# An MLP seam on one core: an operand split ahead of the last squares, two banks taken between the last sums, one block asked for ahead of a store

## The chip, the cores and the metric

One Trainium2 chip, of which one core is used. The metric is the device time of one execution in microseconds (us). Every number below is of one program, profiled once and timed in three further runs.

## The reference

Two layers of a streaming encoder on 1024 tokens of width 1024, all in fp32. Each layer has a mixer (gated MLP and sparse attention in layer 0, banded attention in layer 1) and then this feed-forward part, which is all that the change touches:

```
def sqrelu_mlp(xn, w1, w2):
    return jnp.square(jax.nn.relu(xn @ w1)) @ w2
...
    f = sqrelu_mlp(rms_norm(h, g[2]), ffn_w1[i], ffn_w2[i])
    h = h + rms_norm(f, g[3])
```

`w1` is 1024 x 4096 and `w2` 4096 x 1024.

## The kernel before

**Products in splits.** An fp32 operand is split in a high part (a copy rounded to fp32r, made on ScalarE) and a low part (the raw value less the high part). A product of two operands is three matmuls: high by high, high by low, low by high. The low parts of the hidden layer's blocks are made on VectorE, those of the weights on GpSimd.

**Seven products for eight.** Both products of the MLP run in a scheme with seven block products in place of eight, so sums of blocks are made ahead of and behind the matmuls. The first product ("up") runs in rounds of 14 block products k = 0 to 13, seven for an even row block (p = 0) and seven for an odd one (p = 1), on PSUM banks 0 to 3. There are `LOOPS` = 6 looped rounds and a last one that is written out (`last=True`). In each half of a round the VectorE function `pair` adds and subtracts the banks into the buffer h_even or h_odd (in the last round h_end): seven operations that read a bank (L2413 to L2429), then four sums of SBUF with SBUF (L2431, L2433, L2435, L2437), whose results and squared blocks SyncE stores to h_operand_scratch in DRAM (`store_pair`, L836, two transfers). ScalarE applies relu and square in place (`squares_of`, L1804 and L1807).

**The second product ("down").** It has 28 block products z = 0 to 27, in four groups g of seven. Each needs a block of the hidden layer, loaded from h_operand_scratch (`load_h`, L851, 1 MB), and a block of w2 or a sum of such (`load_w`, L858, two transfers of 512 KB for each of four blocks). ScalarE makes both high parts in `down_high` (L1772 for the weights, L1759 for the hidden block), GpSimd the low part of the weights (`down_low`, L1284) and, between these, the four sums of weight blocks of a group (`down_sum`, L1290); VectorE makes the low part of the hidden block (`h_low`, L2384). On TensorE a down product is four quarters q of 12 matmuls, one quarter for each of PSUM banks 4 to 7, so quarter q of product z waits until `take(z - 1, q)` on VectorE has emptied its bank (L2452 copies, L2454 adds; one or two operations of 128x512).

**The seam.** What stands between the last up product (k = 13) and the first down products is ordered by hand in each engine's program. All matmuls have line 463. Every engine runs its queue in order:

- VectorE: in the last half round `h_low(0)` stands between L2421 and L2426. Then come L2429, the four sums, `h_low(1)`, and the loop of takes: take(0,0), take(0,1), h_low(2), take(0,2), take(0,3), take(1,0), and so on with one h_low after the second take of each product.
- ScalarE: `down_high(0)` stands ahead of the last squares (blocks 3, 0 and 2), `down_high(1)` and all others behind them. For z = 1 it makes the weights' part first, which waits for block (0,2) of w2 and for the end of k = 13 (its destination is the buffer of an up operand), then the hidden block's part.
- SyncE: store of the even half (after its sums), `load_h(0)` (after k = 8 has ended), `load_w(0,1)`, `load_w(0,2)`, then, after k = 11 and after the even store has landed (its buffer is written over), `load_h(1)`, `load_w(0,3)`, `load_h(2)`, then the store of the last odd half, then `load_h(3)` once z = 0 has ended.
- GpSimd: low part for z = 0, for z = 1, sum 0 (needs blocks (0,1) and (0,3)), low part for z = 2 (after its high part, made of sum 0), sum 1, low 3, sum 2, low 4, sum 3, low 5, low 6.

Of the kernel before, what the change touches and what calls it, by code (L numbers as in the profile page):

```python
# [22 lines left out]
ALU = mybir.AluOpType  # L23
# [104 lines left out]
def program(nc, x, rel_bias, norm_g, gain_cols, w1, w2, w_in, w_out, w_s, b_s, ln_g, ln_b,  # L128
# [60 lines left out]
    acc = at("acc", [P, NB, D], F32, D0 + 32 * K)  # L189
# [483 lines left out]
    def h_stores(lay, p, n):  # L673

        return 1 + 224 * lay + n
# [144 lines left out]
    def sp_ffn(sp, lay, L):  # L820
# [11 lines left out]
        def store_pair(p, pair, last=False):  # L832

            for blocks in range(2):
                lo_, hi_ = (0, 4) if blocks == 0 else (4, 7)
                sp.dma_start(hopd[lay, pair, lo_:hi_].rearrange("o k r t -> r (o k) t"),  # L836
                             h_buffer(p, last)[blocks][:]).then_inc(h_sp[p], 16)
# [8 lines left out]
        def load_h(z):  # L846

            g, r = PRODUCTS[z]
            products_done(sp, L, z - 3)
            n = pairs_of(g)  # L850
            sp.dma_start(h_split(z, 1, raw=True), hopd[lay, 4 * g:4 * g + n, H_BLOCK[r]].rearrange("k r t -> r k t")).then_inc(h2_ld[z % 3], 16)  # L851
# [17 lines left out]
        sp.wait_ge(h0_mv, 64 * lay + 32)  # L869
        sp_gains(sp, L["stage"] + 1)  # L870
        load_w(0, 0)
        sp.wait_ge(h_ok, sums + 52)
        store_pair(0, slice(12, 13))
        sp.wait_ge(a_full, up_group(L, 14 * LOOPS + 9))
        for p in range(2):
            sp.wait_ge(h_sp[p], h_stores(lay, p, 64))
        load_h(0)
        sp.wait_ge(w1_lo, lows + 98)
        load_w(0, 1)
        sp.wait_ge(a_full, up_group(L, 14 * LOOPS + 10))  # L880
# [843 lines left out]
    def act_ffn(act, L, xn_raw):  # L1724

        sn = L["stage"]

        lay = L["lay"]
        sums, splits, loads = 56 * lay, 98 * lay, 224 * lay

        def relu(j, th):
            f = first_pos(sn, j, th)
            act.wait_ge(a_full, f + 1)
            dst = (last_rows if th else first_rows)[:, j, :]
            nc.scalar.activation(dst, ps[:, f % 4, :], ACT.Relu).then_inc(a_free, 1)
            act.wait_ge(a_free, f + 1)
            nc.scalar.activation(dst, dst, ACT.Square).then_inc(x_hi, 1)

        def x_sum_high(count, k):

            act.wait_ge(x_ok, 12 * lay + count)
            for e in range(2):
                nc.scalar.activation(xsum_hi[k][:, 2 * e:2 * e + 2, :], xsum[:, k, 2 * e:2 * e + 2, :], ACT.Copy).then_inc(x_hi, 1)

        def up_high(k, i, first=False):
            p, o = divmod(k, 7)
            if o < 2 or o == 6:
                act.wait_ge(w1_ld[p], loads + 32 + 32 * i)
            else:
                act.wait_ge(w1_sum, sums + 4 * p + {2: 2, 3: 1, 4: 3, 5: 4}[o] + 8 * i)  # L1750
            act.wait_ge(a_full, w1_slot_free(L, k, first) + 14 * i)
            nc.scalar.activation(w1_split(L, k, 0), w1_operand(L, k), ACT.Copy).then_inc(w1_hi, 1)  # L1752

        def down_high(z):
            g, r = PRODUCTS[z]

            def h_high():
                act.wait_ge(h2_ld[z % 3], 16 * hop_loads(lay, z))
                nc.scalar.activation(h_split(z, 0), h_split(z, 1, raw=True), ACT.Copy).then_inc(h2_hi, 1)  # L1759

            if z > 1:
                h_high()
            if r in W_SUM:
                act.wait_ge(w2_sum, 16 * lay + 4 * g + W_SUM[r])
            else:
                act.wait_ge(w2_ld[W_BLOCK[r]], w_loads(lay, g))
            if z == 0:
                act.wait_ge(a_full, up_group(L, 14 * LOOPS + 9))
            elif z < 3:
                act.wait_ge(a_full, up_group(L, 14 * LOOPS + 14))  # L1770
            products_done(act, L, z - 3)
            nc.scalar.activation(w_split2(z, 0), w_operand2(z), ACT.Copy).then_inc(w2_hi, 1)  # L1772
            if z < 2:
                h_high()

        for j in range(4):
            relu(j, 0)
        for kt in range(KT):
            f = trans_pos(sn, 1, kt)
            act.wait_ge(a_full, f + 1)  # L1780
            nc.scalar.activation(xt[:, 1, 0, kt, :], ps[:, f % 4, :], ACT.Identity,
                                 scale=gcol[:, sn, kt:kt + 1]).then_inc(a_hi, 1)
        xn_raw(sn, 1, 3)
        act.wait_ge(h_st, 128 * sn)
        relu(0, 1)
        x_sum_high(6, 2)
        x_sum_high(8, 0)
        relu(1, 1)
        up_high(0, 0, True)
        up_high(1, 0, True)  # L1790
        x_sum_high(10, 3)
        x_sum_high(12, 1)
        relu(2, 1)
        up_high(2, 0, True)
        up_high(3, 0, True)
        relu(3, 1)
        for k in range(4, 7):
            up_high(k, 0, True)

        def squares_of(p, o, blocks, i, last=False):  # L1800
            act.wait_ge(a_free, up_group(L, 7 * p + o) + 1 + 14 * i)
            n = 112 * lay + 8 * p + {1: 0, 5: 2, 6: 6}[o]
            for j in blocks:
                nc.scalar.activation(h_block(p, j, last), h_block(p, j, last), ACT.Relu).then_inc(h_sq, 1)  # L1804
            for m, j in enumerate(blocks):
                act.wait_ge(h_sq, n + m + 1 + 16 * i)
                nc.scalar.activation(h_block(p, j, last), h_block(p, j, last), ACT.Square).then_inc(h_sq, 1)  # L1807

        def round_(i, last=False):
            for o in range(14):  # L1810
                if o < 7:
                    up_high(7 + o, i)
                elif not last:
                    up_high(o - 7, i + 1)
                if o % 7 == 1:
                    squares_of(o // 7, 1, (1,), i, last)
                if last and o == 12:
                    down_high(0)
                if o % 7 == 5:
                    squares_of(o // 7, 5, (3, 0), i, last)  # L1820
                if o % 7 == 6:
                    squares_of(o // 7, 6, (2,), i, last)

        with act.Fori(0, LOOPS, 1) as i:
            round_(i)
        round_(LOOPS, True)
        for z in range(1, len(PRODUCTS)):
            down_high(z)
            if z == 9:
                act.wait_ge(h0_mv, 64 * (lay + 1))  # L1830
                for u in range(4):
                    nc.scalar.activation(hid[:, u, 0, :], hid_raw[:, u, 1, :], ACT.Copy).then_inc(w2_hi, 1)
            if z == 23:
                products_done(act, L, 20)
                for n in range(L["tf"] + 4, L["tf"] + 8):
                    split_hi(act, n)
# [516 lines left out]
    def dve_ffn(dve, L, xn_low, link):  # L2353
# [3 lines left out]
        lay = L["lay"]  # L2357
# [24 lines left out]
        def h_low(z):  # L2382
            dve.wait_ge(h2_hi, 28 * lay + z + 1)
            nc.vector.tensor_tensor(h_split(z, 1), h_split(z, 1, raw=True), h_split(z, 0).bitcast(F32),  # L2384
                                    ALU.subtract).then_inc(h2_lo, 1)

        def pair(p, i, bank0, last=False):

            b = [h_block(p, j, last) for j in range(7)]
# [9 lines left out]
            def squared(n):  # L2399
                dve.wait_ge(h_sq, 112 * lay + 8 * p + n + 16 * i)  # L2400
# [26 lines left out]
            nc.vector.tensor_tensor(b[0], b[0], o5, ALU.add).then_inc(a_free, 1)  # L2427
            m6 = m(6)
            nc.vector.tensor_tensor(b[2], b[2], m6, ALU.subtract).then_inc(a_free, 1)  # L2429
            squared(6)  # L2430
            nc.vector.tensor_tensor(b[0], b[1], b[0], ALU.subtract).then_inc(h_ok, 1)  # L2431
            sum_to(1)
# [2 lines left out]
            nc.vector.tensor_tensor(b[5], b[4], b[1], ALU.add).then_inc(h_ok, 1)  # L2435
            squared(8)
            nc.vector.tensor_tensor(b[6], b[4], b[2], ALU.subtract).then_inc(h_ok, 1)  # L2437

        def take(z, q):

            g, r = PRODUCTS[z]
            f = L["bf"] + 4 * z + q
            dve.wait_ge(b_full, f + 1)
            if z:
                dve.wait_ge(b_free, f - 3)
            if z == 0 and q == 0:
                dve.wait_ge(h_sp[1], h_stores(lay, 1, 192))
            o = ps[:, 4 + f % 4, :]
            for th, half in QUARTERS[r]:
                e = acc[:, 4 * th + q, half * 512:(half + 1) * 512]  # L2450
                if g == 0 and (r, th, half) in FIRST_TAKE:
                    last = nc.vector.tensor_copy(e, o)  # L2452
                else:
                    last = nc.vector.tensor_tensor(e, e, o, ALU.add)  # L2454
            last.then_inc(b_free, 1)

        xn_low(sn, 1, 0, KT)
        dve.wait_ge(a_free, trans_pos(sn, 1, 3) + 1)
# [17 lines left out]
                    pair(p, i2 * 2 + e_, bank0 + 14 * e_)  # L2476
        for p in range(2):
            pair(p, LOOPS, bank0 + 14 * LOOPS, last=True)
        h_low(1)
        for z in range(len(PRODUCTS)):  # L2480
            for q in range(4):
                take(z, q)
                if q == 1 and z + 2 < len(PRODUCTS):
                    h_low(z + 2)
        dve.wait_ge(b_free, L["bf"] + 112)
        c22 = acc[:, 4:8, 512:1024]
# [442 lines left out]
```

## Time and profile before

| | us |
|---|---|
| median of three runs | 2560.14 |
| lowest and highest | 2557.98, 2561.67 |
| the profiled execution's own time | 2559.28 |
| its span, first to last instruction | 2557.5 |
| TensorE busy in the span | 2420.0 (95%) |
| VectorE, ScalarE, GpSimd busy | 1696.1, 1184.8, 1465.2 |

The profile gives every instruction's start and duration on its engine and, where an engine sat idle, whose end it seems to have waited for. Times in the rows are us from the start of the span, durations of one instruction us or ns as the view says. The seam occurs twice: near 1225 us (layer 0) and near 2226 us (layer 1). A duration of VectorE or GpSimd can hold time in which the instruction was issued but could not go on.

### The profile page before, as it was taken

What the parts mean: (1) busy time and instruction counts of PE and PEld (TensorE: products, weight loads), DVE (VectorE), ACT (ScalarE), POOL (GpSimd) and SP (SyncE); (2) the same over time, 40 slices, a digit from 0 to 9 for tenths busy, and PEclk for the clock granted to TensorE, in tenths of its full rate; (3) what the DMA queues carried; (4) which work ended last, traced back from release to release, by engine and by line L of the source; (5) the groups of instructions that cost most, each with busy time, mean ns of one, the idle gap of its engine ahead of it and who ended that gap; (6) DMA issues with size and microseconds to landing.
All of it is one profiled execution on the core that took longest, in us unless ns stands there. A gap on an engine that the chain in (4) does not pass through costs nothing.

```text
span 2557.5 us, 34064 instructions
## 1 busy us (share of the span) xinstructions
PE 2420.0 (95%) x11680; PEld 1990.3 (78%) x11680; DVE 1696.1 (66%) x2857; ACT 1184.8 (46%) x2025; POOL 1465.2 (57%) x819
## 2 busy tenths in 40 slices
PE   7899999898997999999999999988899999999997
PEld 6689888776775878888788887867677888878886
DVE  5469998667774596555765676176668656566676
ACT  5443533656654374444443335265556444434331
POOL 2111678645553139877778632457715887578951
PEclk9999999899999999999999999989999999999999
DMA  5380644643555624555744444655553554754343
GB/s 150 64 128 26 139 104 138 221 115 88 153 141 178 209 67 141 169 146 166 246 137 163 148 151 124 155 147 139 126 181 99 154 162 135 249 189 146 115 140 132
DMA packets 323428, 369.64 MB, mean 145 GB/s; under 512 B 13826, under 2 KB 221730, under 8 KB 320980
## 3 DMA queue, kind: packets, MB, share of 16 engines
q1 hardware_dynamic: 314660, 351.95, 47.0%
q10 hardware_dynamic: 8352, 15.21, 2.0%
q8 instruction: 83, 1.36, 0.2%
q0 software_dynamic: 272, 0.62, 0.1%
q14 instruction: 61, 0.50, 0.1%
HBM read 237.18 MB, written 130.55 MB: 144 GB/s over the span
## 4 chain that ended last, share of the span: by engine, by line
PE 77%; POOL 6%; DVE 6%; DMA 4%; issue 4%; ACT 3%; SPq 1%; POOLq 0%; DVEq 0%; ACTq 0%
PE ps L463 74%; PE ps L2656 2%; POOL attn_out L1228 1%; POOL attn_out_split L1230 1%; DMA cat_scratch<-attn_out_split 1%; ACT relu_scores L1492 1%; POOL w_split L418 1%; DVE masks L2056 1%; DMA h_operand_raw<-h_operand_scratch 1%; POOL attn_out_split L1226 1%; POOL attn_out_low L1223 1%; DVE logits L2190 1%; DMA hidden<-cat_scratch 1%; DVE acc L1889 1%; DVE probs_T L2225 1%
## 5 line engine op out<-in xcount | busy, mean ns | idle before, releaser
L463 PE MATMUL ps<-xn_T,w_split 128*128 128x512 f32 (+1 forms) x2928 | 676.5, 390 | 6.5 <-ACT x_sums L1375 5.7
L463 PEld LDWEIGHTS ps<-xn_T,w_split 128*128 128x128 f32 (+1 forms) x2928 | 546.2, 187 | 124.5 <-issue 5.0
L418 POOL TENSOR_TENSOR w_split<-w_raw,w_split 128x1024 fp32r<-128x1024 f32 x80 | 195.3, 2451 | 489.0 <-ACT w_split L411 488.6
L463 PE MATMUL ps<-w_operand,h_operand 128*128 128x512 f32 x2016 | 461.7, 391 | 11.5 <-DVE acc L2452 7.6
L463 PEld LDWEIGHTS ps<-w_operand,h_operand 128*128 128x128 f32 x2016 | 379.9, 189 | 93.3 <-issue 10.7
L1252 POOL TENSOR_TENSOR w_split<-w_raw,w_split 128x512 fp32r<-128x512 f32 x168 | 241.7, 1450 | 105.1 <-ACT w_split L1752 103.6
L463 PE MATMUL ps<-x_sums_high,w_split 128*128 128x512 f32 x896 | 284.7, 389 | 0.0
L1284 POOL TENSOR_TENSOR w_operand<-w_block,w_operand 128x2048 fp32r<-128x2048 f32 x42 | 206.4, 4914 | 111.6 <-ACT w_operand L1772 111.6
L2454 DVE TENSOR_TENSOR acc<-acc,ps 128x512 f32<-128x512 f32 x288 | 185.6, 681 | 127.1 <-PE ps L463 127.0
L463 PE MATMUL ps<-w_split,hidden 128*128 128x512 f32 x960 | 226.7, 397 | 20.7 <-POOL w_split L418 11.9
L463 PEld LDWEIGHTS ps<-w_split,hidden 128*128 128x128 f32 x960 | 183.6, 192 | 61.2 <-issue 11.0
L1759 ACT ACTIVATE h_operand<-h_operand_raw 128x2048 fp32r<-128x2048 f32 (+1 forms) x56 | 95.3, 1702 | 266.7 <-DMA h_operand_raw<-h_operand_scratch 266.7
L2384 DVE TENSOR_TENSOR h_operand<-h_operand_raw,h_operand 128x2048 fp32r<-128x2048 f32 (+1 forms) x56 | 165.0, 2946 | 56.2 <-ACT h_operand L1759 56.0
L463 PEld LDWEIGHTS ps<-x_sums_high,w_split 128*128 128x128 f32 x896 | 168.2, 188 | 34.8
L1752 ACT ACTIVATE w_split<-w_raw 128x512 fp32r<-128x512 f32 x168 | 104.8, 629 | 167.5 <-PE ps L463 163.9
L463 PE MATMUL ps<-x_sums_low,w_split 128*128 128x512 f32 x448 | 174.3, 389 | 0.0
L2076 DVE TENSOR_SCALAR_CACHE_REDUCE sel_flag<-masks,sel_bound 128x1024 uint8<-128x1024 f32 (+2 forms) x192 | 169.0, 942 | 1.1
L463 PE MATMUL ps<-w_split,unit_tile 128*128 128x512 f32 x576 | 158.3, 406 | 5.4 <-issue 4.8
L1656 ACT ACTIVATE probs_T<-ps 128x512 fp32r<-128x512 f32 x144 | 83.3, 593 | 118.3 <-PE ps L2656 115.7
L1338 ACT ACTIVATE junk<-acc 128x1024 f32<-128x1024 f32 x60 | 63.4, 1057 | 154.3 <-DVE acc L2351 134.7
L1290 POOL TENSOR_TENSOR w_block<-w_block,w_block 128x2048 f32<-128x2048 f32 x24 | 129.2, 5384 | 0.0
L2225 DVE TENSOR_TENSOR probs_T<-ps,probs_T 128x512 fp32r<-128x512 f32 x144 | 98.0, 687 | 45.4 <-ACT probs_T L1656 44.4
(279 smaller groups left out, 4248.8 us busy)
## 6 DMA issues: line engine op xcount, KB each, us to landing
h_operand_raw<-h_operand_scratch SPq DMA_DIRECT2D x42, 1024.0 KB, 5.4
w_raw<-in_w SPq DMA_DIRECT2D x72, 512.0 KB, 8.1
w_block<-in_w SPq DMA_DIRECT2D x48, 512.0 KB, 6.0
q_scratch<-q_split SPq DMA_DIRECT2D x128, 128.0 KB, 2.6
cat_scratch<-attn_out_split SPq DMA_DIRECT2D x128, 128.0 KB, 2.6
w_raw<-in_w_in SPq DMA_DIRECT2D x30, 512.0 KB, 5.3
q_tile<-q_scratch ACTq DMA_DIRECT2D x58, 256.0 KB, 2.8
h_operand_scratch<-h_even SPq DMA_DIRECT2D x14, 1024.0 KB, 4.4
```

The lines of the kernel that those rows point to most:

```text
L418: nc.gpsimd.tensor_tensor(whl[:, n0 % 4, 1, :], wraw[:, n0 % 4, :], whl[:, n0 % 4, 0, :].bitcast(F32), ALU.subtract).then_inc(w_lo, 1)
L463: return nc.tensor.matmul(out_ap, stat, mov, start=start, stop=stop)
L1252: nc.gpsimd.tensor_tensor(w1_split(L, k, 1), w1_operand(L, k), w1_split(L, k, 0).bitcast(F32), ALU.subtract).then_inc(w1_lo, 1)
L1284: nc.gpsimd.tensor_tensor(w_split2(z, 1), w_operand2(z), w_split2(z, 0).bitcast(F32), ALU.subtract).then_inc(w2_lo, 1)
L1290: nc.gpsimd.tensor_tensor(dst, x, y, op).then_inc(w2_sum, 1)
L1656: nc.scalar.activation(pT[:, x % 4, 0, :], ps[:, 4 + y % 2, :], ACT.Copy).then_inc(c_hi, 1)
L1752: nc.scalar.activation(w1_split(L, k, 0), w1_operand(L, k), ACT.Copy).then_inc(w1_hi, 1)
L1759: nc.scalar.activation(h_split(z, 0), h_split(z, 1, raw=True), ACT.Copy).then_inc(h2_hi, 1)
L2076: return tick(nc.vector.tensor_scalar(flag[:, n % 2, 0:(picks[k] + 1) * P], row(picks[k]), bound[:, k:k + 1].bitcast(F32), None, op, ALU.a ...
L2225: nc.vector.tensor_tensor(pT[:, x % 4, 1, :], ps[:, 4 + y % 2, :], pT[:, x % 4, 0, :].bitcast(F32), ALU.subtract).then_inc(c_free, 1)
L2384: nc.vector.tensor_tensor(h_split(z, 1), h_split(z, 1, raw=True), h_split(z, 0).bitcast(F32), ALU.subtract).then_inc(h2_lo, 1)
L2454: last = nc.vector.tensor_tensor(e, e, o, ALU.add)
```

## The change

Four edits. `down_high(1)` moves on ScalarE from behind the last squares to just ahead of them (behind `down_high(0)`). On VectorE `take(0,0)`, `h_low(1)` and `take(0,1)` move to stand right behind L2429, ahead of the four last sums; the function `take` is defined earlier for that, with the same text. `h_low(2)` moves by one take, so that it stands behind take(0,2) instead of behind take(0,1). On SyncE the wait for the even sums and the store of the even half move behind `load_h(0)`, which still waits for the end of k = 8.

```diff
         load_w(0, 0)
-        sp.wait_ge(h_ok, sums + 52)
-        store_pair(0, slice(12, 13))
         sp.wait_ge(a_full, up_group(L, 14 * LOOPS + 9))
         for p in range(2):
             sp.wait_ge(h_sp[p], h_stores(lay, p, 64))
         load_h(0)
+        sp.wait_ge(h_ok, sums + 52)
+        store_pair(0, slice(12, 13))
...
                 if last and o == 12:
                     down_high(0)
+                    down_high(1)
                 if o % 7 == 5:
                     squares_of(o // 7, 5, (3, 0), i, last)
...
-        for z in range(1, len(PRODUCTS)):
+        for z in range(2, len(PRODUCTS)):
             down_high(z)
...
             nc.vector.tensor_tensor(b[2], b[2], m6, ALU.subtract).then_inc(a_free, 1)
+            if last and p:
+                take(0, 0)
+                h_low(1)
+                take(0, 1)
             squared(6)
...
-        h_low(1)
         for z in range(len(PRODUCTS)):
-            for q in range(4):
+            for q in range(2 if z == 0 else 0, 4):
                 take(z, q)
-                if q == 1 and z + 2 < len(PRODUCTS):
+                if q == (1 if z else 2) and z + 2 < len(PRODUCTS):
                     h_low(z + 2)
```

## Rows read from the trace of the kernel before

**Rows 1.** TensorE's waits over the whole span: total us, times, longest.
```profile
PE ps L463 <- DVE acc L2452: 7.6, 3, 3.4
```

**Rows 2.** Timeline, TensorE, layer 0: start, us, what, [idle before, releaser].
```profile
1225.25 11.18 PE L463 MATMUL ps<-w_operand,h_operand 128*128 128x512 f32 x48 [0.77 <-DVE h_operand L2384]
1239.81 220.68 PE L463 MATMUL ps<-w_operand,h_operand 128*128 128x512 f32 x960 [3.38 <-DVE acc L2452]
1460.32 38.28 PE L463 MATMUL ps<-w_operand_last,h_operand 128*128 128x512 f32 x168
```

**Rows 3.** Timeline, TensorE, layer 1.
```profile
2226.18 11.17 PE L463 MATMUL ps<-w_operand,h_operand 128*128 128x512 f32 x48 [0.77 <-DVE h_operand L2384]
...
2288.26 174.33 PE L463 MATMUL ps<-w_operand,h_operand 128*128 128x512 f32 x768 [2.06 <-issue]
```

**Rows 4.** Stretches after the first gap, layer 0, then layer 1: busy, granted clock, DMA.
```profile
1242.00:1243.00 1.00, 1.00 (x4) 0.50 0.00 0
...
2242.00:2243.00 1.00, 1.00 (x6) 1.00 0.16 61
```

**Rows 5.** Timeline, VectorE, layer 0.
```profile
1207.03 1.68 DVE L2433 TENSOR_TENSOR h_even_sums<-h_even 128x512 f32<-128x512 f32 x1
...
1222.27 2.92 DVE L2384 TENSOR_TENSOR h_operand<-h_operand_raw,h_operand 128x2048 fp32r<-128x2048 f32 x1 [2.51 <-ACT h_operand L1759]
...
1228.65 0.69 DVE L2431 TENSOR_TENSOR h_end<-h_end 128x512 f32<-128x512 f32 x1 [1.66 <-ACT h_end L1807]
...
1230.71 0.68 DVE L2437 TENSOR_TENSOR h_end_sums<-h_end_sums,h_end 128x512 f32<-128x512 f32 x1
1233.45 5.01 DVE L2384 TENSOR_TENSOR h_operand<-h_operand_raw,h_operand 128x2048 fp32r<-128x2048 f32 x1 [2.05 <-ACT h_operand L1759]
1238.39 2.47 DVE L2452 COPY acc<-ps 128x512 f32<-128x512 f32 x4
```

**Rows 6.** Timeline, GpSimd, layer 0; the last row is of layer 1.
```profile
1206.87 1.30 POOL L1252 TENSOR_TENSOR w_split<-w_raw,w_split 128x512 fp32r<-128x512 f32 x1 [2.05 <-ACT w_split L1752]
1218.43 4.62 POOL L1284 TENSOR_TENSOR w_operand<-w_block,w_operand 128x2048 fp32r<-128x2048 f32 x1 [10.27 <-ACT w_operand L1772]
1231.69 4.62 POOL L1284 TENSOR_TENSOR w_operand<-w_block,w_operand 128x2048 fp32r<-128x2048 f32 x1 [8.64 <-ACT w_operand L1772]
1236.27 6.59 POOL L1290 TENSOR_TENSOR w_block<-w_block,w_block 128x2048 f32<-128x2048 f32 x1
...
1260.66 4.61 POOL L1290 TENSOR_TENSOR w_block<-w_block,w_block 128x2048 f32<-128x2048 f32 x1
...
2283.60 4.57 POOL L1284 TENSOR_TENSOR w_operand<-w_block,w_operand 128x2048 fp32r<-128x2048 f32 x1 [2.03 <-ACT w_operand L1772]
```

**Rows 7.** Timeline, ScalarE, layer 0.
```profile
1216.45 1.90 ACT L1772 ACTIVATE w_operand<-w_block 128x2048 fp32r<-128x2048 f32 x1
...
1226.42 1.16 ACT L1804 ACTIVATE h_end<-h_end 128x512 f32<-128x512 f32 x2 [4.18 <-DVE h_end L2427]
...
1229.71 1.90 ACT L1772 ACTIVATE w_operand<-w_block 128x2048 fp32r<-128x2048 f32 x1
1231.52 1.90 ACT L1759 ACTIVATE h_operand<-h_operand_raw 128x2048 fp32r<-128x2048 f32 x1
...
1242.90 1.91 ACT L1772 ACTIVATE w_operand<-w_block 128x2048 fp32r<-128x2048 f32 x1 [5.76 <-POOL w_block L1290]
```

**Rows 8.** Timeline, SyncE's DMA issues, layer 0: start of the issue and its duration.
```profile
1211.12 1.02 SPq L851 DMA_DIRECT2D h_operand_raw<-h_operand_scratch  x1
...
1219.07 0.37 SPq L851 DMA_DIRECT2D h_operand_raw<-h_operand_scratch  x1
```

**Rows 9.** DMA, three issues: loads at 1211.12, near 1215.7 and at 1219.07; us to landing.
```profile
h_operand_raw<-h_operand_scratch SPq DMA_DIRECT2D x1, 1024.0 KB, 9.2
...
w_block<-in_w SPq DMA_DIRECT2D x1, 512.0 KB, 11.4
...
h_operand_raw<-h_operand_scratch SPq DMA_DIRECT2D x1, 1024.0 KB, 10.8
```

More of the change, by code:

```diff
@@ L2385, in h_low, with take @@
                                     ALU.subtract).then_inc(h2_lo, 1)
+        def take(z, q):
+            g, r = PRODUCTS[z]
+            f = L["bf"] + 4 * z + q
+            dve.wait_ge(b_full, f + 1)
+            if z:
+                dve.wait_ge(b_free, f - 3)
+            if z == 0 and q == 0:
+                dve.wait_ge(h_sp[1], h_stores(lay, 1, 192))
+            o = ps[:, 4 + f % 4, :]
+            for th, half in QUARTERS[r]:
+                e = acc[:, 4 * th + q, half * 512:(half + 1) * 512]
+                if g == 0 and (r, th, half) in FIRST_TAKE:
+                    last = nc.vector.tensor_copy(e, o)
+                else:
+                    last = nc.vector.tensor_tensor(e, e, o, ALU.add)
+            last.then_inc(b_free, 1)
         def pair(p, i, bank0, last=False):
@@ L2437, in pair @@
             nc.vector.tensor_tensor(b[6], b[4], b[2], ALU.subtract).then_inc(h_ok, 1)
[L2439 to L2455, printed above, removed]
         xn_low(sn, 1, 0, KT)
```

## The prediction, made before the changed kernel was run

> **What bounds the kernel now.** I read the page first: TensorE is busy 95% of the span, so only TensorE's idle time and its clock can give anything back. Its waits [rows 1] name the ones that the change is aimed at: it stood 7.6 us, three times, for VectorE's copies out of a bank. The timelines of TensorE place them [rows 2, 3]: 3.38 us ahead of down product z = 1 in layer 0, and in layer 1 two that make up the other 4.2 us (one about as long, one short). Before z = 0 there are 0.77 us in each layer for its low part. So the whole seam holds about 9 us of idle time in two layers. Then the reader should see two differences. In layer 0 the granted clock after the gap is 0.50, that is 1.2 GHz; in layer 1, after as long a gap, it is 1.00 [rows 4]. And in layer 1 TensorE waits once more, 2.06 us ahead of z = 5 at 2288.26, though the releaser is not named: GpSimd's low part for z = 5 ends at 2283.60 + 4.57 = 2288.17 [rows 3, 6]. In layer 0 all runs without a gap from 1239.81 to the end of the stage, so z = 5 starts 16 products before z = 21: 1460.32 - 16 x 10.885 = 1286.2 (10.885 us a product: the 174.33 us of 768 matmuls from 2288.26, less the 0.16 by which a last one outlasts its slot, over 16). In layer 0's time (layer 1 less 0.93, the difference of the two starts of z = 0) layer 1's z = 5 starts at 1287.3. From there on TensorE is never idle in the stage, so I compare the two kernels by the start of z = 5.
>
> **A lock that the rows show.** GpSimd's low part for z = 1 runs 1231.69 to 1236.31. VectorE's h_low(1) is issued at 1233.45 and ends at 1238.46, 2.15 after it. GpSimd's sum 0 is issued at 1236.27 and takes 6.59, where sum 2 takes 4.61: it ends 4.4 after h_low(1) [rows 5, 6]. So each stands still while the other has its turn. The same with z = 0: GpSimd ends at 1223.05, h_low(0) 2.14 later. A small sum is no exception: L2433 issued at 1207.03, behind a GpSimd operation that ends at 1208.17, ends at 1208.71, 1.68 us in place of 0.69 [rows 5, 6]. Four copies out of PSUM take 2.47 under sum 0 [rows 5, 6], so the takes are free of it.
> The Trainium skill (SBUF — State Buffer, SBUF: two separate sides) says this as a rule: VectorE with two SBUF inputs and GpSimd share one port pair, held for the whole instruction, and the other one fully blocks. The trace agrees: 2.15 and 2.14 us after the release. If the port were shared by bandwidth instead, the sums moved by this change would cost their own 2.7 us and the change would gain.
>
> **Load asked for ahead of the store.** load_h(0) waits for k = 8 either way (1210.9) and lands about 1216 instead of 1220.3 [rows 8, 9] (5 us is my estimate: 9.2 behind 1.8 MB of store). ScalarE makes the weights' part until 1218.35 [rows 7], then h_high(0) until 1220.2, so h_low(0) is issued 2 us earlier. It gains nothing: GpSimd's low part for z = 0 has the port until 1223.05 [rows 6], and h_low(0) ends at 1225.2 as before. Below nothing isn't possible, as the matmuls of k = 13 end at 1224.5; above 0.77 neither. I take 0. What it costs: the DMA engines, which the store's two issues set going about 1 us ahead of 1211.12, start 0.9 later, and everything behind is queued in order, so block (0,2) of w2 lands at 1228.0 for 1227.1 (about 1215.7 + 11.4) and the hidden block of z = 1 at 1230.8 for 1229.9 (1219.07 + 10.8) [rows 8, 9].
>
> **z = 1 split ahead of the squares.** ScalarE: the weights' part 1228.0 to 1229.9, the hidden part as soon as it has landed, 1230.8 to 1232.7; that is only 0.7 earlier than before (1231.52 + 1.90 [rows 7]), as the DMA sets it. GpSimd's low part for z = 1: 1230.0 to 1234.6 (before 1236.3). The squares are queued behind ScalarE's wait for the DMA: 1232.7 to 1236.1 (they took 1226.42 to 1229.8 [rows 7]).
>
> **Banks ahead of the sums.** L2429 ends at 1227.0 (L2431 at 1228.65 less 1.66 idle [rows 5]); take(0,0) 1228.3 to 1229.5; h_low(1) is issued at 1232.8, gets the port at 1234.6, ends at 1236.75; take(0,1) ends at 1238.0. Quarter 0 of z = 1 starts at 1236.9 where it was 1239.81: 2.9 us gained in each layer, the gap down to 0.6.
>
> **Where it is given back.** GpSimd's sum 0 takes the port at 1236.75 and has it for 4.6, until E = 1241.35. The four sums now stand here, and L2431 is blocked until E. They end at E + 2.6 = 1243.95 (0.54 after a release as with L2433, then 2.05 as in [rows 5], 1228.65 to 1231.39). Only then take(0,2), to 1245.2. Quarters 0 and 1 end at 1242.3, so quarter 2 waits 3.0 us. GpSimd's low part for z = 2 can start at E + 2.02 (ScalarE 1.91 from E + 0.04 [rows 7], handed over 0.08 later), waits for L2437 and has the port until 1248.5. h_low(2) is issued at 1245.2 and ends at 1250.65; take(0,3), now behind it, at 1251.9. Quarter 3 could go at 1248.1 and starts at 1252.05: 3.95 us more. z = 1 ends at 1254.8; before 1253.5 in layer 0 (1286.2 less three products), slow clock included, and 1251.7 in layer 1.
> The moved sums also hold the last odd store, at 1243.95 for 1231.4, and load_h(3) behind it on SyncE's queue. It is issued some 1.0 later and lands 9.2 after that [rows 9], at 1254.1. ScalarE's two parts for z = 3 end at 1257.9, h_low(3) has the port to 1258.3, GpSimd's low 3 ends at 1262.9. Then as in layer 1 now: sum 2 blocked by h_low(4), 6.67; ScalarE 2.03; low 4, 4.6: 1276.2 (TensorE is ready for z = 4 at 1276.6); sum 3 6.67; ScalarE 2.03; low 5, 4.6: z = 5 starts at 1289.6. That is 3.4 later in layer 0 and 2.3 in layer 1: **+5.7 us**.
>
> **Bounds of what isn't shown.** (a) If h_low(4) is issued after low 3 has ended (by my times it makes it by 0.45 us), sum 2 goes first and takes 4.61 as in layer 0 now [rows 6]; z = 5 then starts at 1287.8, and the total is +2.1. (b) Whether the clock falls: it did once in two gaps of 3.4, which cost 3 us, 13 matmuls at twice 0.227. Two gaps of 3.0 and 3.95 a layer now stand close together. With the fall TensorE itself is last, z = 5 at 1290.4, total up to +7.3; without any, and GpSimd early, z = 5 follows z = 1 by 32.65: +1.4. The mean over (a) and (b) lies near +5.6, and I take it. The profiled time 2559.28 + 5.6 = 2564.9; the median is 0.86 above that execution, so 2565.7.
>
> **Rivals.**
> - Nothing is given back (faster). TensorE gains 2.9 twice: 2560.1 - 5.8 = 2554.3. It needs L2431 to L2437 not to stand behind sum 0, and the chain of low 3 to low 5 not to be last. For it: the waits [rows 1] ask for just this. Against it: L2433's 1.68 us, and z = 5 of layer 1 hangs on GpSimd already. It decides at 1238.0: if sum 0 hasn't started then (block (0,3) landed late) the sums go first.
> - The gain and the loss cancel: sum 0 starts late, or load_h(3) lands soon after its store, and z = 5 starts within 1 us of now in either layer: 2559 to 2562, 2560.5.
> - GpSimd beats L2437 to the port. L2437 is issued at E + 1.9, low 2 at E + 2.02. If it loses, it stands 4.6 more, and with it take(0,2), the store and load_h(3): z = 5 at 1294, 7 to 8 us a layer, 2575.
>
> **How the numbers follow.** The order as worked out has 0.60, with 2561 to 2568 as its own range; cancelling 0.20; nothing given back 0.10; L2437 beaten 0.10. A change under 0.2% (5.1 us) is about what can't be told from none. Of the first case six in ten lie above that. Slower: 0.36 + 0.10 = 0.46. Same: 0.24 + 0.20 = 0.44. Faster: 0.10. The range leaves out the last case and most of the gaining one: 2557 to 2571.
>
> **What would show it.** h_low(0) issued near 1220 and about 5 us long, z = 0 started at the same time as before; the gap ahead of z = 1 under 1 us; L2431 as long as 3 us or more; two gaps of 3 to 4 us inside z = 1, ahead of quarters 2 and 3; load_h(3) issued near 1245; z = 5 started 1 to 4 us later. I would be wrong if L2431 lasts 0.7, if the hidden block of z = 1 lands before 1229 or after 1233 (sum 0 would then go ahead of h_low(1)), or if TensorE has no gap inside z = 1.

## The result, and the profile after

The changed kernel takes 2564.70 us (median of 16 runs, 2560.65 to 2567.51) against 2560.12 us before (16 runs, 2557.73 to 2563.82): 4.6 us more, ratio 1.0017, 95% interval 1.0011 to 1.0024. The profiled execution took 2565.25 us with a span of 2563.5.

TensorE's waits for a bank copy over the whole span (total us, times, longest) answer to [rows 1]:

```profile
PE ps L463 <- DVE acc L2401: 9.1, 4, 2.5
```

Two waits in each layer now stand where three stood in all, and their total is larger. The timeline of TensorE, layer 0 and then layer 1, shows where (start us, us, what, [idle before, releaser]; here and below a long last row ends where its view ends, not where TensorE stops; w_operand_last starts with z = 21); it answers to [rows 2, 3]:

```profile
1225.92 11.22 PE L463 MATMUL ps<-w_operand,h_operand 128*128 128x512 f32 x48 [0.77 <-DVE h_operand L2385]
1238.01 5.74 PE L463 MATMUL ps<-w_operand,h_operand 128*128 128x512 f32 x24 [0.87 <-DVE h_operand L2385]
1246.28 4.61 PE L463 MATMUL ps<-w_operand,h_operand 128*128 128x512 f32 x12 [2.54 <-DVE acc L2401]
1252.83 39.55 PE L463 MATMUL ps<-w_operand,h_operand 128*128 128x512 f32 x166 [1.95 <-DVE acc L2401]
...
1464.03 36.20 PE L463 MATMUL ps<-w_operand_last,h_operand 128*128 128x512 f32 x159
...
2230.55 11.17 PE L463 MATMUL ps<-w_operand,h_operand 128*128 128x512 f32 x48 [0.77 <-DVE h_operand L2385]
2242.42 5.76 PE L463 MATMUL ps<-w_operand,h_operand 128*128 128x512 f32 x24 [0.69 <-DVE h_operand L2385]
2250.71 4.44 PE L463 MATMUL ps<-w_operand,h_operand 128*128 128x512 f32 x12 [2.54 <-DVE acc L2401]
2257.26 36.12 PE L463 MATMUL ps<-w_operand,h_operand 128*128 128x512 f32 x151 [2.11 <-DVE acc L2401]
...
2468.43 38.28 PE L463 MATMUL ps<-w_operand_last,h_operand 128*128 128x512 f32 x168
```

The gap ahead of z = 0 is the same 0.77. z = 1 starts 12.1 us after z = 0 instead of 14.6; then TensorE stands twice, ahead of quarters 2 and 3. The 12 matmuls of quarter 2 take 4.61 us, where 12 at full clock take 2.9. VectorE, layer 0, answers to [rows 5] (L2385 is h_low, L2401 a take, L2454 to L2460 the four last sums):

```profile
1220.87 5.00 DVE L2385 TENSOR_TENSOR h_operand<-h_operand_raw,h_operand 128x2048 fp32r<-128x2048 f32 x1 [0.43 <-ACT h_operand L1759]
...
1233.85 4.11 DVE L2385 TENSOR_TENSOR h_operand<-h_operand_raw,h_operand 128x2048 fp32r<-128x2048 f32 x1 [3.54 <-ACT h_operand L1759]
1237.88 1.27 DVE L2401 COPY acc<-ps 128x512 f32<-128x512 f32 x2
1239.08 3.90 DVE L2454 TENSOR_TENSOR h_end<-h_end 128x512 f32<-128x512 f32 x1
...
1244.34 0.69 DVE L2460 TENSOR_TENSOR h_end_sums<-h_end_sums,h_end 128x512 f32<-128x512 f32 x1
1244.94 1.28 DVE L2401 COPY acc<-ps 128x512 f32<-128x512 f32 x2
1246.14 5.44 DVE L2385 TENSOR_TENSOR h_operand<-h_operand_raw,h_operand 128x2048 fp32r<-128x2048 f32 x1
...
1264.49 5.89 DVE L2385 TENSOR_TENSOR h_operand<-h_operand_raw,h_operand 128x2048 fp32r<-128x2048 f32 x1 [0.24 <-ACT h_operand L1759]
```

GpSimd in the same stretch answers to [rows 6]:

```profile
1219.11 4.61 POOL L1284 TENSOR_TENSOR w_operand<-w_block,w_operand 128x2048 fp32r<-128x2048 f32 x1 [10.27 <-ACT w_operand L1772]
...
1235.76 6.66 POOL L1290 TENSOR_TENSOR w_block<-w_block,w_block 128x2048 f32<-128x2048 f32 x1
1244.45 4.98 POOL L1284 TENSOR_TENSOR w_operand<-w_block,w_operand 128x2048 fp32r<-128x2048 f32 x1 [2.03 <-ACT w_operand L1772]
...
1263.63 4.59 POOL L1290 TENSOR_TENSOR w_block<-w_block,w_block 128x2048 f32<-128x2048 f32 x1
...
1274.84 4.61 POOL L1290 TENSOR_TENSOR w_block<-w_block,w_block 128x2048 f32<-128x2048 f32 x1
1281.48 4.62 POOL L1284 TENSOR_TENSOR w_operand<-w_block,w_operand 128x2048 fp32r<-128x2048 f32 x1 [2.03 <-ACT w_operand L1772]
```

Read the two together. h_low(0) is issued 2 us sooner and lasts 5.00, until 2.15 after GpSimd's 1223.72. L2454 lasts 3.90 and ends 0.56 after sum 0 (1242.42): the four sums stand behind sum 0 at the port. Only then comes take(0,2), and behind h_low(2), 5.44 long, take(0,3). The granted clock of layer 0 inside quarter 2 and inside z = 2 (busy, matmuls, clock, DMA share, GB/s) answers to [rows 4]:

```profile
1247.00:1248.00 1.00, 1.00 (x4) 0.50 1.03 385
1254.00:1255.00 1.00, 1.00 (x4) 0.50 0.36 137
```

It is 1.2 GHz after each of the two gaps, and in layer 1 too. To compare kernels I take, in each profiled execution, the time from the start of z = 0 to the start of z = 21. Before it is 235.07 us in layer 0 (1460.32 - 1225.25) and 236.25 in layer 1; after, 238.11 (1464.03 - 1225.92) and 237.88. The sum is 4.67 more, close to the 4.6 by which the medians differ. The two profiled executions differ by 5.97 in all, so 1.3 us of that lies outside the seams.

### The profile page after: what moved, and what is told of

Read it like the earlier page. It is cut to its first block, busy times and chain, and to the rows that moved or that the text cites. A ratio compares the mean times of both kernels' runs of the same rounds, so it can differ in the third digit from the quotient of the medians.

```text
span 2563.5 us, 34064 instructions
## 1 busy us (share of the span) xinstructions
PE 2425.8 (95%) x11680; PEld 1995.4 (78%) x11680; DVE 1711.0 (67%) x2857; ACT 1185.3 (46%) x2025; POOL 1460.6 (57%) x819
## 4 chain that ended last, share of the span: by engine, by line
PE 77%; DVE 7%; POOL 6%; DMA 4%; ACT 3%; issue 3%; SPq 0%; POOLq 0%; DVEq 0%; ACTq 0%
PE ps L463 74%; PE ps L2660 2%; POOL attn_out L1228 1%; POOL attn_out_split L1230 1%; DMA cat_scratch<-attn_out_split 1%; DMA h_operand_scratch<-h_even_sums 1%; ACT relu_scores L1492 1%; POOL w_split L418 1%; DVE masks L2057 1%; DMA h_operand_raw<-h_operand_scratch 1%; POOL attn_out_split L1226 1%; DVE h_operand L2385 1%; POOL attn_out_low L1223 1%; DVE logits L2191 1%; DVE probs_T L2226 1%
## 5 line engine op out<-in xcount | busy, mean ns | idle before, releaser
L463 PE MATMUL ps<-w_split,hidden 128*128 128x512 f32 x960 | 226.6, 397 | 20.7 <-POOL w_split L418 11.9
L2385 DVE TENSOR_TENSOR h_operand<-h_operand_raw,h_operand 128x2048 fp32r<-128x2048 f32 (+1 forms) x56 | 173.8, 3104 | 47.3 <-ACT h_operand L1759 47.1
L463 PE MATMUL ps<-k_split,q_tile 128*128 128x192 f32 (+4 forms) x592 | 121.3, 330 | 3.2 <-DVE row_min_all L2206 2.5
```

Source lines behind the costliest of these rows:

```text
L463: return nc.tensor.matmul(out_ap, stat, mov, start=start, stop=stop)
```

## The experiments

All were timed in turns with the kernel before. "Seam" is the sum of the two distances just named, less the 471.32 of before; "median" is less the median of before in the same comparison. Every "seam" is from one profiled execution.

| kernel | z = 1 after z = 0, layers 0 and 1 | seam | median | ratio, 95% interval |
|---|---|---|---|---|
| the change | 12.1, 11.9 | +4.7 | +4.6 | 1.0017 (1.0011 to 1.0024) |
| load_first_only | 14.5, 14.6 | +0.1 | +1.2 | 1.0003 (0.9994 to 1.0012) |
| scalar_edit_only | 23.6, 17.9 | +10.2 | +7.8 | 1.0030 (1.0020 to 1.0040) |
| vector_edit_only | 13.3, 13.3 | +9.6 | +9.8 | 1.0033 (1.0021 to 1.0045) |
| without_load_edit | no gap | +2.7 | +3.0 | 1.0010 (1.0001 to 1.0019) |
| sum0_held | 12.3, 11.6 | +8.4 | +6.3 | 1.0024 (1.0015 to 1.0033) |
| all_takes_first | 11.8, 11.4 | +8.4 | +9.4 | 1.0030 (1.0018 to 1.0042) |
| all_takes_store_later | 11.5, 11.5 | +4.4 | +5.0 | 1.0018 (1.0009 to 1.0027) |
| changed_late_lows | 12.6, 11.5 | -1.5 | -1.7 | 0.9990 (0.9981 to 0.9999) |
| late_lows | 14.6, 14.6 | -2.5 | -3.1 | 0.9987 (0.9977 to 0.9996) |
| takes_before_split | 13.3, 13.3 | +1.2 | -0.2 | 0.9995 (0.9986 to 1.0004) |
| takes_and_late_lows | 13.3, 13.3 | -5.8 | -6.9 | 0.9970 (0.9958 to 0.9982) |
| best_again (the same kernel) | 13.3, 13.3 | -6.1 | -7.8 | 0.9968 (0.9957 to 0.9980) |

**One edit at a time.** load_first_only is the kernel before with the SyncE edit alone; without_load_edit is the changed kernel with that edit taken back.

> The kernel before with one of the four edits: the even half is stored behind the load for z = 0. Theory (the port decides): the load lands about 4 us sooner, h_low(0) is issued near 1220 but lasts 5 us, because GpSimd has the port until 1223; z = 0 starts at the same distance (0.77 us) from the last up matmul. The later landing of the other blocks (about 1 us) is hidden behind the squares and GpSimd's low part for z = 1. Time 2560, within 1.5 us of the kernel before. Rival (the load was the bound): both gaps of 0.77 close, 2558.6. Rival (the DMA shift is what made the change slower): 2 us or more above before.

Two rows of VectorE in layer 0, h_low(0) and h_low(1):

```profile
1221.75 4.99 DVE L2384 TENSOR_TENSOR h_operand<-h_operand_raw,h_operand 128x2048 fp32r<-128x2048 f32 x1 [0.43 <-ACT h_operand L1759]
1234.99 5.00 DVE L2384 TENSOR_TENSOR h_operand<-h_operand_raw,h_operand 128x2048 fp32r<-128x2048 f32 x1 [2.05 <-ACT h_operand L1759]
```

h_low(0) comes sooner and lasts 4.99, z = 0 is 0.77 behind k = 13 as before. The edit alone moves nothing that can be measured.

> The changed kernel with the old order of store and load. Theory: the transfers for z = 1 land 1 us sooner (2 in layer 1), so h_low(1), sum 0 and with it the four last sums come about 1 us sooner; the gap ahead of z = 1 closes altogether, those ahead of quarters 2 and 3 stay. 2563, about 3 us above before instead of 4.6. Rival (the DMA order does the harm): 2560 or less, no gaps inside z = 1.

Measured 2562.90. z = 0 and z = 1 run on without a gap, ScalarE's weights part for z = 1 starts 1.9 and 0.5 us after z = 0 instead of 3.3 and 3.0, and the gaps inside z = 1 stay (2.41 and 3.57 in layer 0). So the SyncE edit is free alone but costs 2 us of seam beside the ScalarE edit, which takes away what had hidden the later landing. That size rests on the two profiled executions: the ratios, 1.0017 and 1.0010, have intervals that overlap.

vector_edit_only keeps only VectorE's edit (`take(0,0)`, `h_low(1)`, `take(0,1)` ahead of the sums, `h_low(2)` behind take(0,2)), scalar_edit_only only `down_high(1)` ahead of the squares.

> Only VectorE's part of the change: take(0,0), h_low(1), take(0,1) ahead of the last sums, ScalarE and SyncE as before. Theory: the high part for z = 1 comes at 8.2 us after z = 0 as before, so h_low(1) ends at 13.2 and z = 1 starts at 13.3; the sums then stand behind sum 0 until 17.8 and all that follows is 1.3 us later than in the changed kernel: gaps ahead of quarters 2 and 3 stay, z = 5 at 64 to 65: 2566, 6 us above before. Rival (the harm is in ScalarE's squares waiting for the DMA): 2560 or less.

> Only ScalarE's part of the change: both parts for z = 1 split ahead of the last squares. Theory: GpSimd's low part for z = 1 then ends at 8.5, before the squares are there, so sum 0 has the port until 13.1, the sums end at 15.7, and h_low(1), still behind them, meets the low part for z = 2 and ends near 22: one gap of 10 us or more ahead of z = 1 in each layer, 2570 to 2580. Rival (operands split sooner can only help): 2558 to 2560.

vector_edit_only took 2569.55: the gaps came (0.89 and 3.55 in layer 0), but the size was 9.8 for 6. Quarter 3 started 28.1 us after z = 0, near the 28.2 that the theory makes (26.9 in the changed kernel, and 1.3); behind it the granted clock was low for about 6.8 us in each layer, where the changed kernel has 3.4, and z = 5 started at 66.3 for 64 to 65. scalar_edit_only took 2567.48; VectorE's L2432 (the first sum), the next h_low, and TensorE, layer 0:

```profile
1236.23 4.95 DVE L2432 TENSOR_TENSOR h_end<-h_end 128x512 f32<-128x512 f32 x1 [7.03 <-ACT h_end L1807]
1243.15 6.58 DVE L2385 TENSOR_TENSOR h_operand<-h_operand_raw,h_operand 128x2048 fp32r<-128x2048 f32 x1
...
1251.08 49.20 PE L463 MATMUL ps<-w_operand,h_operand 128*128 128x512 f32 x208 [12.45 <-DVE acc L2453]
```

The order came as expected in layer 0, with a gap of 12.45 us. In layer 1 the blocks of w2 landed sooner, the first sum got through, h_low(1) was issued 0.23 us ahead of the low part for z = 2 instead of 0.50 behind it, and the gap was 6.72, so the time is below the 2570 that I gave. Each of the two edits alone is worse than both together.

**Is it the port, or the squares?** sum0_held adds a wait to the changed kernel:

```diff
+            if g == 0:
+                pool.wait_ge(h_ok, sums + 56)
             down_sum(g, 0, b12, b22, b12, ALU.subtract)
```

> The changed kernel with one wait added: GpSimd starts sum 0 only when the four last sums are done. Theory (L2431 stands behind sum 0 at the shared port): L2431 lasts 0.7 us instead of 3.9, take(0,2) ends before quarter 2 wants its bank, so the first of the two gaps inside z = 1 goes; sum 0 then ends some 4 us later, which GpSimd's chain hands on, so z = 5 starts no sooner than in the changed kernel: 2563 to 2567. Rival (L2431 waits for ScalarE's squares, which stand behind the DMA of z = 1): L2431 still ends no sooner than about 17 us after the start of z = 0, and the gap stays.

VectorE's first sum and TensorE, layer 0:

```profile
1240.10 0.67 DVE L2456 TENSOR_TENSOR h_end<-h_end 128x512 f32<-128x512 f32 x1
...
1239.04 8.46 PE L463 MATMUL ps<-w_operand,h_operand 128*128 128x512 f32 x36 [1.09 <-DVE h_operand L2387]
1251.01 9.87 PE L463 MATMUL ps<-w_operand,h_operand 128*128 128x512 f32 x36 [3.51 <-DVE acc L2403]
```

The sum lasts 0.67 instead of 3.90, and quarters 0 to 2 run in one piece; the squares, which come as late as in the changed kernel, hold nothing. It is sum 0 at the port. Quarter 3 still waits, 3.51 us, for take(0,3) behind an h_low(2) of 5.80 us. The time is no better (2566.45), as sum 0 now is late and GpSimd's chain with it: its low part for z = 5 ends at 1291.87, z = 5 starts at 1291.96.

**Does the order of takes pay?** all_takes_first puts the other two takes ahead of the sums as well, and h_low(2) right behind the sums; all_takes_store_later also moves the last store behind `load_h(3)`:

```diff
                 take(0, 1)
+                take(0, 2)
+                take(0, 3)
...
             if z == 0:
+                sp.wait_ge(h_ok, sums + 56)
+                store_pair(1, slice(13, 14), last=True)
```

> The changed kernel with take(0,2) and take(0,3) also moved ahead of the four sums, and h_low(2) behind the sums. Theory (takes stand behind sums that are blocked by sum 0): L2431 still lasts over 1 us, but z = 1 runs without a gap; a new wait of about 3 us comes ahead of z = 2 for h_low(2), the store and the load for z = 3 stay as late as in the changed kernel, and z = 5 starts 60 to 64 us after z = 0 (before 60.9 and 62.1): 2561, 1 above before, bounds 2558 to 2564. Rival (the loss comes from the late store and load alone): no better than the changed kernel, 2564.7.

> As the last one, and the store of the last odd half moved behind the load for z = 3, so that this load no longer waits for the sums. Theory: it lands near 1243 as before the change, GpSimd's low part for z = 3 follows sum 1 without a wait, z = 5 starts 58.7 to 61.6 us after z = 0: 2557.5, 2.5 below before. Rival (the store and load are hidden anyway): same time as the kernel with only the takes moved.

Both missed: 2569.35 and 2564.96. z = 1 does run without a gap, but z = 2 waits 3.2 us for a take that stands behind h_low(2), and z = 5 for GpSimd. GpSimd in layer 0 of all_takes_store_later (L1285 low parts for z = 3, 4, 5, L1291 sums 2 and 3), and TensorE's z = 5:

```profile
1255.71 6.67 POOL L1285 TENSOR_TENSOR w_operand<-w_block,w_operand 128x2048 fp32r<-128x2048 f32 x1
1262.35 6.67 POOL L1291 TENSOR_TENSOR w_block<-w_block,w_block 128x2048 f32<-128x2048 f32 x1
1271.04 4.61 POOL L1285 TENSOR_TENSOR w_operand<-w_block,w_operand 128x2048 fp32r<-128x2048 f32 x1 [2.03 <-ACT w_operand L1773]
1275.61 6.68 POOL L1291 TENSOR_TENSOR w_block<-w_block,w_block 128x2048 f32<-128x2048 f32 x1
1284.32 4.57 POOL L1285 TENSOR_TENSOR w_operand<-w_block,w_operand 128x2048 fp32r<-128x2048 f32 x1 [2.03 <-ACT w_operand L1773]
...
1288.99 11.39 PE L463 MATMUL ps<-w_operand,h_operand 128*128 128x512 f32 x49 [2.07 <-issue]
```

Where VectorE is early it asks for the port first, and each such turn makes a GpSimd operation 2 us longer: the chain of GpSimd ends at 1288.89, z = 5 starts at 1288.99. My bound had left out that the turns themselves depend on how early VectorE comes.

**Who asks first.** late_lows is the kernel before with h_low(4) and h_low(5) behind the fourth take; changed_late_lows is all_takes_store_later with the same edit:

```diff
-                if q == 1 and z + 2 < len(PRODUCTS):
+                if q == (3 if z in (2, 3) else 1) and z + 2 < len(PRODUCTS):
```

> The kernel before with h_low(4) and h_low(5) behind the fourth instead of the second take of their product. Theory (who asks first for the port decides): in layer 1 sums 2 and 3 then last 4.6 us instead of 6.67, h_low stands behind them and runs while ScalarE makes the next high part; z = 5 of layer 1 starts about 60 us after z = 0 instead of 62.1, layer 0 unchanged: 2557.8. Rival (sums take 6.67 for another reason, such as the DMA): no change.

> The kernel with all takes ahead of the sums and the last store behind the load for z = 3, and h_low(4), h_low(5) two takes later. Theory (those two h_lows made sums 2 and 3 last 6.67): both last 4.6, z = 5 starts about 59 us after z = 0 where it was 62.8: 2559, 6 below the same kernel without it. Rival: no change, 2565.

Measured 2557.00 and 2557.98. In layer 1 of the kernel before, h_low(4) is issued 1.23 us ahead of sum 2:

```profile
2260.39 3.43 DVE L2384 TENSOR_TENSOR h_operand<-h_operand_raw,h_operand 128x2048 fp32r<-128x2048 f32 x1 [0.63 <-ACT h_operand L1759]
...
2261.62 6.67 POOL L1290 TENSOR_TENSOR w_block<-w_block,w_block 128x2048 f32<-128x2048 f32 x1
```

In layer 1 of late_lows it comes behind sum 2; then GpSimd's sums 2 and 3:

```profile
2266.11 2.28 DVE L2384 TENSOR_TENSOR h_operand<-h_operand_raw,h_operand 128x2048 fp32r<-128x2048 f32 x1
...
2260.85 4.62 POOL L1290 TENSOR_TENSOR w_block<-w_block,w_block 128x2048 f32<-128x2048 f32 x1
2272.82 4.60 POOL L1290 TENSOR_TENSOR w_block<-w_block,w_block 128x2048 f32<-128x2048 f32 x1
```

They last 4.6 where they lasted 6.67 before, and TensorE no longer waits ahead of z = 5 in either kernel. Layer 0 of late_lows was expected unchanged, but its seam is 1.4 us shorter: the granted clock was low for about 3.4 us there instead of 6.8. In layer 1 it was low for 6.8 us, where it had not fallen before, and the seam is still 1.1 shorter. changed_late_lows is 7 us below the same kernel without the edit (2564.96, timed in another comparison; each against its own kernel before: +5.0 and -1.7).

**A version that beats both.** takes_before_split leaves the sums where they were and puts take(0,0) and take(0,1) between them and h_low(1), with h_low(2) behind take(0,3); takes_and_late_lows has this edit and that of late_lows.

```diff
+        take(0, 0)
+        take(0, 1)
         h_low(1)
```

> The kernel before with take(0,0) and take(0,1) ahead of h_low(1), behind the four sums, nothing else of the change; h_low(2) behind take(0,3). Theory: z = 1 starts with the end of h_low(1), 13.3 us after z = 0 instead of 14.6, and has no gap inside; layer 1 stays bound by GpSimd ahead of z = 5 (62.1), layer 0 gains 1.3 to 3: 2558. Rival (the chain of GpSimd binds both layers once TensorE comes earlier): 2560, with a wait for GpSimd in layer 0 as well.

> Both of the last two edits on the kernel before. Theory: TensorE's gap ahead of z = 1 falls to 2.1 us, and GpSimd's chain ends early enough in both layers that z = 5 starts 57.5 to 59 us after z = 0 (before 60.9 and 62.1): 2554, 6 us below before. Rival: the two gains overlap in layer 1 and the clock falls as often as before, 2557.5.

> The kernel before with two takes ahead of h_low(1) and h_low(4), h_low(5) two takes later, once more: 2553, 7 below before; anything above 2556 would mean that the first measurement was luck.

takes_before_split took 2559.99: z = 1 starts at 13.3, and GpSimd's 6.67 sums bind both layers ahead of z = 5, as the rival had it. With both edits TensorE in layer 0 and layer 1 is:

```profile
1226.58 11.20 PE L463 MATMUL ps<-w_operand,h_operand 128*128 128x512 f32 x48 [0.78 <-DVE h_operand L2384]
1239.84 60.37 PE L463 MATMUL ps<-w_operand,h_operand 128*128 128x512 f32 x258 [2.06 <-DVE h_operand L2384]
...
2235.92 69.25 PE L463 MATMUL ps<-w_operand,h_operand 128*128 128x512 f32 x297 [2.09 <-DVE h_operand L2384]
```

Beside the 0.78 ahead of z = 0, one gap of 2.1 us is left in each layer. It took 2553.21, and in the second comparison 2551.89 (ratio 0.9968, 0.9957 to 0.9980), 6.9 and 7.8 us below the kernel before and about 12 below the change. One of the seven executions of the second comparison, the profiled one, took 2559.43; its seams are as short as in the first (-6.1), so that loss lies outside them. What binds next is GpSimd again: in layer 0 of that execution the clock did not fall and still z = 5 started 58.5 us after z = 0, against 58.4 with the fall in the first, and each of the low parts for z = 2 to 5 ends 0.07 us before TensorE loads that product's first weights (1254.75 and 1254.82 for z = 2).

## Why the prediction was right, and where it wasn't

- **The time.** 2565.7 was forecast, with a range of 2557 to 2571; 2564.7 was measured. That the two are within 1 us is in part luck: the sum went by GpSimd's chain, z = 5 at 64.4 us after z = 0, and this chain ended at 60.2 and held nothing; TensorE's own path with its slow stretches gave 63.9. The +5.6 that was taken is called a mean, but its weights are not given; the four values +2.1, +5.7, +7.3 and +1.4 taken evenly make 4.1.
- **Load ahead of the store, 0 us.** load_first_only shows 0 for the edit alone (+0.1 of seam). In the change it was worth 2 us of seam in two layers, so the term was mis-sized there. The delay of the blocks behind it was forecast at 0.9 us; against without_load_edit ScalarE's weights part for z = 1 starts 1.4 us later in layer 0 and 2.5 in layer 1, the hidden block's part 1.4 and 4.1.
- **z = 1 at 11.7 after z = 0** (1236.9). It came at 12.1 and 11.9.
- **Sums behind sum 0.** Forecast end of the sums 18.7 us after z = 0, measured 19.1 (1244.34 + 0.69 - 1225.92). sum0_held shows the cause. L2460, the last sum, did get the port ahead of GpSimd's low part for z = 2, by 0.1 us; the rival with 2575 didn't occur.
- **The two gaps inside z = 1, 3.0 and 3.95.** They were 2.54 and 1.95. Both sizes were off: I let the clock fall only behind both gaps, but it fell behind the first as well. Quarter 2 took 4.61 instead of 2.9, inside the time that quarter 3 had to wait for take(0,3) anyway. The wait ended when forecast (quarter 3 at 26.9 after z = 0, forecast 26.8), so this slow stretch cost nothing.
- **Sums 2 and 3 of 6.67, GpSimd last ahead of z = 5.** This step missed. h_low(4) was issued at 1264.49, 0.86 after sum 2, which took 4.59; it is bound (a), the other side of a margin that I had put at 0.45 us. Sum 3 took 4.61 too, which bound (a) had left at 6.67, and the low part for z = 5 ended at 1286.10. With the clock's fall TensorE itself is last up to z = 5: quarter 3 at 26.9, 2.7 for it, 32.7 for three products, makes 62.3; z = 5 started at 63.9 (238.11 less 16 x 10.885), so the second fall cost 1.6 us, where I had 3. Slices of one us from the slow stretch before and from the second one after (layer 0); in both the clock falls in the slice ahead of the first one shown:

```profile
1239.00:1240.00 1.00, 0.19 (x1) 0.50 0.95 303
...
1245.00:1246.00 1.00, 1.00 (x4) 0.61 0.00 0
...
1254.00:1255.00 1.00, 1.00 (x4) 0.50 0.36 137
...
1257.00:1258.00 1.00, 1.00 (x6) 0.94 0.00 0
```

It was low for about 6.8 us before and for about 3.4 us after. Together the seams are +4.7 for +5.7.
- **Late store and load for z = 3.** ScalarE's h_high(3) starts at 1254.94, 29.0 after z = 0; forecast 28.9. It wasn't on the path in the end, but all_takes_store_later against all_takes_first, 4 us of seam, shows that it is as soon as the rest is ordered otherwise.
- **The rivals.** "Nothing is given back" fell with L2454's 3.90 us; "the gain and the loss cancel" with z = 5, which started 3.0 us later after z = 0 in layer 0 and 1.6 in layer 1, where it asked for less than 1.

The runs leave open why the clock fell in layer 0 and not in layer 1 of the kernel before, after gaps of 3.4 us each, and why it was low for 3.4 us in some seams and for 6.8 in others.

## What to carry to other kernels

Ahead of moving an operation on VectorE, look at what GpSimd runs at that moment: an operation with two SBUF inputs that meets one there lasts until the other's end and then most of its own time (2.15 us more for 128x2048, 0.54 to 0.56 for 128x512), and everything in its queue waits as well, takes of banks included. Decide on purpose which engine asks first: let the one with slack ask second, so that its turn falls in a time when the other one waits for a third engine (here the 2.03 us in which GpSimd waits for ScalarE's high part). And count a gap as gained only when the chain that binds next, here GpSimd's up to z = 5, is earlier too.

## What the runs showed that was not expected

- The clock fell to 1.2 GHz behind gaps of 2.54 and 1.95 us in one seam; before, one gap of 3.38 was followed by a fall and one of 3.40 was not; in best_again, one of 2.11 was and one of 2.12 was not.
- Two edits that cost 8 and 10 us each alone cost 3 together (without_load_edit). As I read the timelines, each sets the time at which the other meets sum 0; no run separates this further.
- Moving two h_lows of 2.3 us by two takes, with nothing else, is worth 3.1 us (by the ratio's interval 1 to 6).
